# Eight seven-product sets instead of six in the down stages of a macaron decoder layer, with a set's sums two half slots later in VectorE's order

## The chip, the cores and the metric

The kernel runs on one core of a Trainium2 chip. The metric is the device time of one execution, in microseconds, as the median of three runs. All matrix work is on TensorE (PE), rounding to the multiplication format on ScalarE (ACT), remainders and sums on VectorE (DVE), a few powers and copies through DRAM on GpSimd (POOL); SyncE (SP) issues the loads of the weights.

## The reference

One layer: `x = x + 0.5 * norm(SwiGLU_1(norm(x)))`, an attention mixer, and a second SwiGLU block of the same form. All is float32, 256 rows, 2048 columns. What matters here is the feed-forward block, which occurs twice:

```
def swiglu(h, w_in, w_out):
    gu = h @ w_in                      # 256 x 2048 @ 2048 x 11008
    g, u = jnp.split(gu, 2, axis=-1)
    return (jax.nn.silu(g) * u) @ w_out   # 256 x 5504 @ 5504 x 2048
```

The last product, `a @ w_out` with `a = silu(g) * u`, is the *down stage*. There are two of them, one for each feed-forward block.

## The kernel before

**Numbers in two parts.** Each weight tile `raw` arrives in float32. ACT rounds it into `w_hi` (L1063), DVE makes the remainder `w_lo = raw - w_hi` (L1641). The activations are split in the same way into `a_hi` and `a_lo`. A *block product* is one tile of 128 rows of `a` (128 x 128) times 128 x 512 of weights. It takes three matmuls of 512 columns: hi times hi (L703), hi times lo (L704), lo times hi (L705).

**Slots and half slots.** A down stage works on two *column pairs* one after the other, each of two groups of 512 output columns (`par` 0 and 1). Within a column pair `DOWN_SLOTS` lists slots by hand; every slot is one of four places in the ring `raw` and is handled in two *half slots*. A half slot is the unit of all three engines: ACT makes its `w_hi` (up to 128 x 1024), DVE its `w_lo`, PE its products. `w_hi` and `w_lo` have four places each, one per half slot, so ACT may write half slot s only when PE has done half slot s-4 (`act.wait_ge(multiplied, s - 3)`). ACT and DVE run three half slots ahead in program order (`LEAD`): step p of either handles half slot p+3.

- A *standard slot* (`STD`) holds four 128-row tiles of the weights of one column group. Each of its half slots has 4 block products (2 tiles by 2 row halves of `a`). The slots (0, 10) and (1, 10) hold only three tiles, so their second half has 2.
- A *set* takes 256 rows of weights in both column groups, that is 2 x 2 blocks against 2 x 2 blocks of `a`, and needs seven block products instead of eight. It fills two slots, `SET_RAW` and `SET_SUMS`, four half slots that this text calls R1, R2, S1 and S2, with 2, 2, 2 and 1 products. R1 uses the raw weights as they came; R2 needs the third result of the sums of weights, S1 and S2 the others. DVE makes these sums with three instructions (L1633 to L1635, in `down_split`): 128 x 1024, 128 x 512, 128 x 512. ACT waits for them (`set_sums`) before R2's `w_hi`.

On the other side, a *combination* of `a` is needed for each two sets (a group, `DOWN_GROUPS`): DVE joins hi and lo again (L1508, two instructions), makes four sums (L1515 to L1518), ACT rounds them (L1112), DVE makes the remainder (L1522). `make_sets` gives these three parts. Groups 0 and 1 are made in the stage before; group 2 in the first column pair of the down stage, by hooks: `hooks[p]` runs ahead of step p on its engine. In the same place the last tiles of `a` are split (`rest_of_a`, L1529).

**Order of the work.** PE goes through the slots in the order of the list. The last four half slots of a column pair are standard ones. In the second column pair they are worked by row half (`SKEW`): all products of rows 0 to 127 first, then those of rows 128 to 255, so that norm and residual of the first rows run on the other engines beside the second. After the first down stage the mixer's first projection follows, after the second the output.

Of the kernel before, what the change touches and what calls it, by code (L numbers as in the profile page):

```python
# [90 lines left out]
    return len(FAST_PAIRS) * k + len([f for f in FAST_PAIRS if f < i])  # L91


DOWN_GROUPS = 3
DOWN_SETS = 2 * DOWN_GROUPS
SET_RAW, SET_SUMS = range(4, 6)

# [1 line left out]
def down_slots():  # L99

    s = iter(range(DOWN_SETS))

    def both():
        n = next(s)
        return [(SET_RAW, n), (SET_SUMS, n)]

    def std(*parts):
        return [(STD, (par, 4 * i, min(4, FT - 4 * i))) for par, i in parts]
    return (std((0, 3), (0, 4), (1, 3)) + both() + std((0, 5)) + both() + std((1, 4), (0, 6)) + both() + std((1, 5))
            + both() + std((0, 7), (1, 6)) + both() + std((0, 8)) + both() + std((1, 7), (1, 8))  # L110
            + std((0, 9), (0, 10), (1, 9), (1, 10)))


DOWN_SLOTS = down_slots()
# [8 lines left out]
def down_kind(r):  # L123

    return DOWN_SUBS[r] if r < len(DOWN_SUBS) else (STD, (0, 0, 4), r % 2)
# [90 lines left out]
def layer_kernel(nc, x, ffn1_norm_pre, ffn1_w_in, ffn1_w_out, ffn1_norm_post, mix_norm_pre, w_in,  # L216
                 diff_lambda, diff_subln, swa_sinks, w_branch_diff, w_branch_swa, w_out,
                 mix_norm_post, ffn2_norm_pre, ffn2_w_in, ffn2_w_out, ffn2_norm_post, out):
    with ExitStack() as ctx:
# [9 lines left out]
        def sb(name, shape, dt, at):  # L229
# [40 lines left out]
                  for m in range(MT)]  # L270
        assert 4 * FAST * P + (MT + 1) * CW <= FT * SEQ - spare
        places = [(r_x, r_x + 16 * FAST * P), (r_x + 32 * FAST * P, r_x + 48 * FAST * P),
                  (r_h + 4 * HALF, r_h + 4 * HALF + 16 * FAST * P)]
        assert len(places) == DOWN_GROUPS
        set_hi = [sb(f"set_hi{g}", [P, 4, 2, P], F32R, hi) for g, (hi, _) in enumerate(places)]
        set_raw = [sb(f"set_raw{g}", [P, 4, 2, P], F32, lo) for g, (_, lo) in enumerate(places)]
# [332 lines left out]
        def _(pe):  # L609
# [158 lines left out]
            def down_sets(b8, f, uses, turn_first=None):  # L768

                def from_set(c, s):  # L770
                    g = s // 2
                    return set_hi[g][:, c, s % 2, :], set_lo[g][:, c, s % 2, :]

                def parts(r):

                    kind, arg, half = DOWN_SUBS[r]
                    if kind == STD:
                        par, k, tiles = arg
                        return [(par, m, from_a(k + 2 * half + i, m), i) for m in range(MT)
                                for i in range(down_blocks(r))]  # L780
                    if kind == SET_RAW and half == 0:
                        return [(0, 0, from_a(2 * arg + 1, 0), 0), (2, 0, from_a(2 * arg, 0), 1)]
                    if kind == SET_RAW:
                        return [(0, 1, from_a(2 * arg + 1, 1), 0), (1, 0, from_set(3, arg), 1)]
                    if half == 0:
                        return [(2, 1, from_set(0, arg), 0), (2, 2, from_set(2, arg), 1)]
                    return [(2, 3, from_set(1, arg), 0)]

                def ready(t, p):

                    kind, arg, half = DOWN_SUBS[p]
                    if p == 0:
                        pe.wait_ge(acc_free[0], 2 * (uses[0] + t))
                    if p == 2 * DOWN_SLOTS.index((STD, (1, 12, 4))):
                        pe.wait_ge(acc_free[1], 2 * (uses[1] + t))
                    if kind == STD and t == 0 and half == 0:
                        pe.wait_ge(a_ready, 2 * ((PAIRS + 1) * f + arg[1] // 4 + 1))
                    if kind == SET_RAW and half == 0:
                        if t == 0:
                            pe.wait_ge(set_ready, DOWN_GROUPS * f + arg // 2 + 1)  # L800
                        if arg == 0 and 2 * f + t > 0:
                            pe.wait_ge(partial_out, 2 * f + t)

                for t in range(2):
                    todo = [(p, part) for p in range(DOWN_LEN) for part in parts(p)]
                    if t:
                        late = [x for x in todo if x[0] >= DOWN_LEN - SKEW]
                        todo = todo[:-len(late)] + [x for m in range(MT) for x in late if x[1][1] == m]
                    where = [part[:2] for _, part in todo]
                    for n, (p, (group, m, lhs, i)) in enumerate(todo):  # L810
                        s = 8 * b8 + t * DOWN_LEN + p
                        skewed = t == 1 and p >= DOWN_LEN - SKEW
                        if n == 0 or todo[n - 1][0] != p:
                            if turn_first and skewed and m == 1 and p == DOWN_LEN - 2:
                                turn_first()
                            if not (skewed and m):
                                ready(t, p)
                                pe.wait_ge(lo_ready, s + 1)
                        o = tp[:, m, :] if group == 2 else acc[:, group, m, :]
                        mm = block(o, lhs, s, i, CW, n == where.index((group, m)), (group, m) not in where[n + 1:])  # L820
                        if n + 1 == len(todo) or todo[n + 1][0] != p:
                            if not skewed or m:
                                mm.then_inc(multiplied, 1)
                            elif p == DOWN_LEN - 1:
                                mm.then_inc(tile0_done, 1)
# [178 lines left out]
        def _(act):  # L1004
# [109 lines left out]
            def round_a(k, i):  # L1114
                act.wait_ge(blocks_in, 64 * ((PAIRS + 1) * k + i + 1))
                for m in range(MT):
                    nc.scalar.activation(pair_tiles(a_hi, i, m), landed(i, m), ACT.Copy).then_inc(a_hi_ready, 1)
# [43 lines left out]
            def down_sets(b8, f, uses, g_d, after):  # L1161
                k = 2 * f
                act.wait_ge(multiplied, 8 * b8)
                act.dma_start(gain[:], g_d[0:1, :].partition_broadcast(P)).then_inc(gain_in, 16)

                def copy_first(t):
                    act.wait_ge(multiplied, 8 * b8 + t * DOWN_LEN + SHARED_END)
                    nc.scalar.activation(y[0][:, 2 * t * CW:(2 * t + 1) * CW], tp[:, 0, :], ACT.Copy)\
                        .then_inc(first_copied, 1)

                def square_y(n, m):
                    act.wait_ge(acc_free[n % 2], 2 * (uses[n % 2] + n // 2) + m + 1)
                    square(Q_Y[k] + 2 * n + m, y[m][:, n * CW:(n + 1) * CW], ssq[:, m, n:n + 1])

                end = DOWN_LEN - SKEW
                hooks = {12: lambda: round_a(f, PAIRS), 16: lambda: round_sets(f, DOWN_GROUPS - 1),
                         SHARED_END: lambda: copy_first(0), end + 1: lambda: (square_y(0, 0), square_y(0, 1)),
                         DOWN_LEN + 1: lambda: (square_y(1, 0), square_y(1, 1)),
                         DOWN_LEN + SHARED_END: lambda: copy_first(1),
                         DOWN_LEN + end + 1: lambda: (square_y(2, 0), square_y(2, 1), square_y(3, 0))}  # L1180
                if after is not None:
                    hooks[2 * DOWN_LEN - 1] = lambda: piece_parts(after)(0, 1)
                for p in range(2 * DOWN_LEN):
                    if p in hooks:
                        hooks[p]()
                    down_split(b8, f, p)
                square_y(3, 1)
# [170 lines left out]
        def _(dve):  # L1358
# [139 lines left out]
            def make_sets(f, g):  # L1498

                def join():  # L1500
                    dve.wait_ge(a_ready, 2 * ((PAIRS + 1) * f + g + 1))
                    if g < DOWN_GROUPS - 1:
                        dve.wait_ge(stage_ready, 2 * fast_count(f, PAIRS))
                        if f:
                            dve.wait_ge(x_saved, 16)
                    for m in range(MT):
                        v = slice(m * P, (m + 1) * P)
                        ins = nc.vector.tensor_tensor(joined[g // 2][m][:], a_hi[:, 4 * g:4 * g + 4, v].bitcast(F32),  # L1508
                                                      a_lo[:, 4 * g:4 * g + 4, v].bitcast(F32), ALU.add)
                    link(ins)  # L1510
# [111 lines left out]

            def down_split(b8, f, p):
                s = 8 * b8 + p + LEAD
                kind, arg, half = down_kind(p + LEAD + 1)
                if kind == SET_RAW and half == 0:
                    g = (s + 1) // 2
                    x, v = raw[:, g % 4], raw[:, (g + 1) % 4]
                    dve.wait_ge(raw_in[g % 4], 16 * (g // 4 + 1))
                    dve.wait_ge(raw_in[(g + 1) % 4], 16 * ((g + 1) // 4 + 1))  # L1630
# [13 lines left out]
            def down_sets(b8, f, uses, factor):  # L1644
# [41 lines left out]
                def first_row():  # L1686
# [3 lines left out]
                    add(3, 0)  # L1690
                    post_var(0)
                    scale_y(3, 0)
                sets = make_sets(f, DOWN_GROUPS - 1)

                def join():
                    dve.wait_ge(multiplied, 8 * b8)
                    sets[1]()
                end, n8 = DOWN_LEN - SKEW, DOWN_LEN
                (a0, b0), (a1, b1) = partials(0), partials(1)
                hooks = {13: lambda: rest_of_a(f, PAIRS), 14: join, 15: sets[2], 18: sets[4],  # L1700
                         SHARED_END + 1: a0, SHARED_END + 2: b0, end: lambda: both(0, end),
                         end + 2: lambda: (scale_y(0, 0), scale_y(0, 1)),
                         n8: lambda: both(1, n8), n8 + 2: lambda: (scale_y(1, 0), scale_y(1, 1)),
# [279 lines left out]
```

## Time and profile before

| | |
|---|---|
| time before, median of 3 | 2019.49 us (2019.32 to 2019.75) |
| the profiled execution's own time | 2019.31 us |
| its span, first to last instruction | 2017.2 us |
| PE busy | 1989.1 us, 99% of the span |
| DVE busy | 1468.5 us, 73% |
| ACT busy | 1072.2 us, 53% |
| weights and the rest read from HBM | 404.65 MB |

The profiled execution is one of the kind that was timed; its time is 2.1 us more than its span. Matmuls overlap, so a matmul's own duration (0.39 us) says little and the distance of two starts says what one costs. A gap on PE shows as a longer distance. The first down stage runs from 475.2 us to 706 us of the span, the second from 1779 us to 2007.5 us. The mean granted TensorE clock of the core is 0.999.

### The profile page before, as it was taken

To read this page: it belongs to the slowest core of one execution; us is meant where nothing else is said; L and a number is where in the kernel's file an instruction comes from. 1 tells how busy PE (TensorE), PEld (TensorE's weight loads), DVE (VectorE), ACT (ScalarE), POOL (GpSimd) and SP (SyncE) were. 2 spreads that over 40 slices of the span, in tenths; PEclk is the share of its full clock that TensorE was granted. 3 is DMA by queue.
4 is the path that set the end of the run, shared out by engine and by line. 5 is a ranking of instruction groups with operands and counts; after the bars stand their busy time and mean duration, and the time that the engine had idled before them with its cause. 6 is when DMAs were issued, how large, how long until landed. Compare 5 with 4: busy or idle time off the path is not lost.

```text
span 2017.2 us, 23520 instructions
## 1 busy us (share of the span) xinstructions
PE 1989.1 (99%) x9082; PEld 1645.5 (82%) x9082; DVE 1468.5 (73%) x1692; ACT 1072.2 (53%) x1384; POOL 90.0 (4%) x149
## 2 busy tenths in 40 slices
PE   8999999999999999999999999999999999999998
PEld 6888888888788778888888888878888888888886
DVE  6788888767868674556655565587888887678676
ACT  6555555545545454445555554465555564455453
POOL 0000000000000000000100000000000001000000
PEclk9999999999999999999999999999999999999999
DMA  6777777767566655554544456557777777666564
GB/s 236 236 241 235 238 229 240 245 201 235 188 214 232 218 167 188 172 188 162 167 153 160 158 186 218 189 188 232 236 240 231 240 234 253 201 222 217 182 238 148
DMA packets 204345, 421.56 MB, mean 209 GB/s; under 512 B 9505, under 2 KB 18002, under 8 KB 203090
## 3 DMA queue, kind: packets, MB, share of 16 engines
q1 hardware_dynamic: 195794, 388.16, 58.1%
q0 software_dynamic: 7984, 28.84, 5.0%
q10 hardware_dynamic: 464, 3.15, 0.4%
q8 instruction: 68, 1.11, 0.2%
q14 instruction: 35, 0.29, 0.0%
HBM read 404.65 MB, written 15.47 MB: 208 GB/s over the span
## 4 chain that ended last, share of the span: by engine, by line
PE 60%; DVE 2%; ACT 1%; issue 1%; DVEq 0%; POOLq 0%; POOL 0%; ACTq 0%
PE acc L630 9%; PE acc L632 9%; PE acc L631 9%; PE acc L703 8%; PE acc L705 8%; PE acc L704 8%; PE tp L705 2%; PE tp L703 2%; PE tp L704 2%; PE tp L657 1%; PE tp L930 1%; PE tp L904 1%; PE tp L914 1%; DVE w_lo L1374 0%; DVE raw L1633 0%
## 5 line engine op out<-in xcount | busy, mean ns | idle before, releaser
L1039 ACT ACTIVATE w_hi<-raw 128x1024 fp32r<-128x1024 f32 (+1 forms) x400 | 404.1, 1023 | 314.5 <-PE acc L705 212.1
L1407 DVE TENSOR_TENSOR w_lo<-raw,w_hi 128x1024 fp32r<-128x1024 f32 (+1 forms) x400 | 465.1, 1177 | 137.2 <-ACT w_hi L1039 134.7
L1374 DVE TENSOR_TENSOR w_lo<-raw,w_hi 128x1024 fp32r<-128x1024 f32 x219 | 266.4, 1224 | 243.9 <-ACT w_hi L1017 243.5
L703 PE MATMUL acc<-w_hi,h_hi 128*128 128x512 f32 (+1 forms) x928 | 354.3, 382 | 0.7 <-DVE w_lo L1407 0.7
L705 PE MATMUL acc<-w_hi,h_lo 128*128 128x512 f32 (+1 forms) x928 | 354.0, 382 | 0.0
L704 PE MATMUL acc<-w_lo,h_hi 128*128 128x512 f32 (+1 forms) x928 | 354.0, 381 | 0.0
L1017 ACT ACTIVATE w_hi<-raw 128x1024 fp32r<-128x1024 f32 x219 | 228.7, 1055 | 205.0 <-PE acc L632 203.4
L1063 ACT ACTIVATE w_hi<-raw 128x1024 fp32r<-128x1024 f32 (+1 forms) x221 | 219.7, 998 | 204.7 <-PE acc L705 162.1
L1641 DVE TENSOR_TENSOR w_lo<-raw,w_hi 128x1024 fp32r<-128x1024 f32 (+1 forms) x221 | 248.9, 1145 | 102.1 <-ACT w_hi L1063 100.9
L630 PE MATMUL acc<-w_hi,h_hi 128*128 128x512 f32 x736 | 294.0, 399 | 10.4 <-DVE w_lo L1374 6.3
L632 PE MATMUL acc<-w_hi,h_lo 128*128 128x512 f32 x736 | 287.9, 391 | 0.0
L631 PE MATMUL acc<-w_lo,h_hi 128*128 128x512 f32 x736 | 287.2, 390 | 0.0
L703 PE MATMUL acc<-w_hi,a_hi 128*128 128x512 f32 x544 | 213.3, 392 | 1.4 <-DVE w_lo L1641 0.5
L704 PE MATMUL acc<-w_lo,a_hi 128*128 128x512 f32 x544 | 211.8, 389 | 0.0
L705 PE MATMUL acc<-w_hi,a_lo 128*128 128x512 f32 x544 | 211.7, 389 | 0.0
L703 PEld LDWEIGHTS acc<-w_hi,h_hi 128*128 128x128 f32 x928 | 174.2, 188 | 33.3 <-DVE w_lo L1407 1.5
L705 PEld LDWEIGHTS acc<-w_hi,h_lo 128*128 128x128 f32 x928 | 174.2, 188 | 31.3
L704 PEld LDWEIGHTS acc<-w_lo,h_hi 128*128 128x128 f32 x928 | 174.2, 188 | 31.1
L630 PEld LDWEIGHTS acc<-w_hi,h_hi 128*128 128x128 f32 x736 | 138.8, 189 | 40.3 <-issue 10.4
L632 PEld LDWEIGHTS acc<-w_hi,h_lo 128*128 128x128 f32 x736 | 138.6, 188 | 30.0
L631 PEld LDWEIGHTS acc<-w_lo,h_hi 128*128 128x128 f32 x736 | 139.0, 189 | 27.1
L703 PEld LDWEIGHTS acc<-w_hi,a_hi 128*128 128x128 f32 x544 | 102.1, 188 | 27.9 <-DVE w_lo L1641 7.1
(194 smaller groups left out, 2322.5 us busy)
## 6 DMA issues: line engine op xcount, KB each, us to landing
raw<-in_ffn_w_in SPq DMA_DIRECT2D x126, 1024.0 KB, 5.1
raw<-in_w_in SPq DMA_DIRECT2D x68, 1024.0 KB, 5.2
raw<-in_ffn_w_out SPq DMA_DIRECT2D x56, 1024.0 KB, 5.1
raw<-in_ffn_w_in SPq DMA_DIRECT2D x68, 512.0 KB, 4.4
raw<-in_ffn_w_out SPq DMA_DIRECT2D x48, 512.0 KB, 5.2
raw<-in_w_out SPq DMA_DIRECT2D x16, 1024.0 KB, 5.1
raw<-in_ffn_w_in SPq DMA_DIRECT2D x16, 768.0 KB, 4.5
bounce<-blocks POOLq DMA_DIRECT2D x20, 512.0 KB, 3.7
```

Of the source, the lines that this page charges most:

```text
L630: nc.tensor.matmul(o, xh, wh, start=first, stop=False)
L631: nc.tensor.matmul(o, xh, wl, start=False, stop=False)
L632: mm = nc.tensor.matmul(o, xl, wh, start=False, stop=last)
L703: nc.tensor.matmul(o[:, 0:width], x[0], wh, start=first, stop=False)
L704: nc.tensor.matmul(o[:, 0:width], x[0], wl, start=False, stop=False)
L705: return nc.tensor.matmul(o[:, 0:width], x[1], wh, start=False, stop=last)
L1017: nc.scalar.activation(w_hi[:, s % 4], raw[:, g % 4, s % 2 * 2:s % 2 * 2 + 2], ACT.Copy)\
L1039: nc.scalar.activation(w_hi[:, s % 4, 0:n], raw[:, g % 4, s % 2 * 2:s % 2 * 2 + n], ACT.Copy)\
L1063: nc.scalar.activation(w_hi[:, s % 4, 0:n], raw[:, g % 4, s % 2 * 2:s % 2 * 2 + n], ACT.Copy)\
L1374: nc.vector.tensor_tensor(w_lo[:, s % 4], raw[:, g % 4, s % 2 * 2:s % 2 * 2 + 2], w_hi[:, s % 4].bitcast(F32), ALU.subtract).then_inc(lo_r ...
L1407: nc.vector.tensor_tensor(w_lo[:, s % 4, 0:n], raw[:, g % 4, s % 2 * 2:s % 2 * 2 + n], w_hi[:, s % 4, 0:n].bitcast(F32), ALU.subtract).the ...
L1641: nc.vector.tensor_tensor(w_lo[:, s % 4, 0:n], raw[:, g % 4, s % 2 * 2:s % 2 * 2 + n], w_hi[:, s % 4, 0:n].bitcast(F32), ALU.subtract).the ...
```

## The change

The number of groups goes from 3 to 4, so eight sets instead of six in each column pair, over the weight rows of tiles 0 to 15. Two standard slots less remain. The list of slots is written anew: before, the sets lie with one and two standard slots between them in turn; now with one between any two, and the seventh and eighth have the short slot (1, 10) between them. The sums of a set were made by DVE ahead of `w_lo` of the half slot before R1; now ahead of `w_lo` of R2. Group 3's combination comes into the first column pair too, and the hooks lie at other steps.

```
-DOWN_GROUPS = 3
+DOWN_GROUPS = 4
@@ down_slots
-    return (std((0, 3), (0, 4), (1, 3)) + both() + std((0, 5)) + both() + std((1, 4), (0, 6)) + both() + std((1, 5))
-            + both() + std((0, 7), (1, 6)) + both() + std((0, 8)) + both() + std((1, 7), (1, 8))
-            + std((0, 9), (0, 10), (1, 9), (1, 10)))
+    return (std((0, 4), (0, 5), (1, 4)) + both() + std((1, 5)) + both() + std((0, 6)) + both() + std((1, 6))
+            + both() + std((0, 7)) + both() + std((1, 7)) + both() + std((0, 8)) + both() + std((1, 10)) + both()
+            + std((0, 9), (0, 10), (1, 8), (1, 9)))
@@ places of the combinations
-                  (r_h + 4 * HALF, r_h + 4 * HALF + 16 * FAST * P)]
+                  (r_h + 4 * HALF, r_h + 4 * HALF + 16 * FAST * P), (r_h + 2 * HALF, r_h + 10 * HALF)]
@@ scalar, down_sets
-                hooks = {12: lambda: round_a(f, PAIRS), 16: lambda: round_sets(f, DOWN_GROUPS - 1),
+                hooks = {10: lambda: round_a(f, PAIRS), 20: lambda: round_sets(f, 2), 32: lambda: round_sets(f, 3),
@@ vector, down_split
-                kind, arg, half = down_kind(p + LEAD + 1)
-                if kind == SET_RAW and half == 0:
-                    g = (s + 1) // 2
+                kind, arg, half = down_kind(p + LEAD)
+                if kind == SET_RAW and half == 1:
+                    g = s // 2
@@ vector, down_sets
-                hooks = {13: lambda: rest_of_a(f, PAIRS), 14: join, 15: sets[2], 18: sets[4],
+                hooks = {11: lambda: rest_of_a(f, PAIRS), 16: join, 17: sets[2], 22: sets[4], 28: more[1], 29: more[2], 34: more[4],
```

VectorE in the first column pair before the change, from the standard slot ahead of the third set (`w_lo` rows are one half slot each; a 128x512 one is S2):

```order
L1529 TENSOR_TENSOR a_lo<-blocks,a_hi 128x3x128 x2
L1641 TENSOR_TENSOR w_lo<-raw,w_hi 128x1024
L1508 TENSOR_TENSOR joined_0_85<-a_hi,a_lo 128x512
L1508 TENSOR_TENSOR joined_1_86<-a_hi,a_lo 128x512
L1641 TENSOR_TENSOR w_lo<-raw,w_hi 128x1024
L1515 TENSOR_TENSOR set_raw_79<-joined_0_85,joined_1_86 128x256
L1516 TENSOR_TENSOR set_raw_79<-joined_1_86 128x256
L1517 TENSOR_TENSOR set_raw_79<-set_raw_79,joined_0_85 128x256
L1518 TENSOR_TENSOR set_raw_79<-joined_0_85,set_raw_79 128x256
L1641 TENSOR_TENSOR w_lo<-raw,w_hi 128x1024
L1633 TENSOR_TENSOR raw<-raw 128x1024
L1634 TENSOR_TENSOR raw<-raw 128x512
```

VectorE at the third set of the changed kernel: three `w_lo` (T1 and T2 of the standard slot, and R1), then the join, the set's sums, R2's `w_lo`, the four sums of the combination, and S1's `w_lo`:

```order
L1641 TENSOR_TENSOR w_lo<-raw,w_hi 128x1024 x3
L1508 TENSOR_TENSOR joined_0_88<-a_hi,a_lo 128x512
L1508 TENSOR_TENSOR joined_1_89<-a_hi,a_lo 128x512
L1633 TENSOR_TENSOR raw<-raw 128x1024
L1634 TENSOR_TENSOR raw<-raw 128x512
L1635 TENSOR_TENSOR raw<-raw 128x512
L1641 TENSOR_TENSOR w_lo<-raw,w_hi 128x1024
L1515 TENSOR_TENSOR set_raw_80<-joined_0_88,joined_1_89 128x256
L1516 TENSOR_TENSOR set_raw_80<-joined_1_89 128x256
L1517 TENSOR_TENSOR set_raw_80<-set_raw_80,joined_0_88 128x256
L1518 TENSOR_TENSOR set_raw_80<-joined_0_88,set_raw_80 128x256
L1641 TENSOR_TENSOR w_lo<-raw,w_hi 128x1024
```

The join stood three steps ahead of the sums of a set and now stands directly ahead of them; the combination's four sums now come between the `w_lo` of R2 and of S1. The same rows stand once more in each first column pair, for group 3 at the fifth set. In the changed kernel the set after it has the remainder of the combination directly ahead of its sums:

```order
L1641 TENSOR_TENSOR w_lo<-raw,w_hi 128x512
L1641 TENSOR_TENSOR w_lo<-raw,w_hi 128x1024 x3
L1522 TENSOR_TENSOR set_lo_84<-set_raw_80,set_hi_76 128x1024
L1633 TENSOR_TENSOR raw<-raw 128x1024
L1634 TENSOR_TENSOR raw<-raw 128x512
L1635 TENSOR_TENSOR raw<-raw 128x512
L1641 TENSOR_TENSOR w_lo<-raw,w_hi 128x1024 x2
```

VectorE at a set of the second column pair, where no hooks lie, before the change, from the sums of one set to the `w_lo` of T1 behind it:

```order
L1633 TENSOR_TENSOR raw<-raw 128x1024
L1634 TENSOR_TENSOR raw<-raw 128x512
L1635 TENSOR_TENSOR raw<-raw 128x512
L1641 TENSOR_TENSOR w_lo<-raw,w_hi 128x1024 x4
L1641 TENSOR_TENSOR w_lo<-raw,w_hi 128x512
L1641 TENSOR_TENSOR w_lo<-raw,w_hi 128x1024
```

And in the changed kernel, where the first row is T1, T2 and R1:

```order
L1641 TENSOR_TENSOR w_lo<-raw,w_hi 128x1024 x3
L1633 TENSOR_TENSOR raw<-raw 128x1024
L1634 TENSOR_TENSOR raw<-raw 128x512
L1635 TENSOR_TENSOR raw<-raw 128x512
L1641 TENSOR_TENSOR w_lo<-raw,w_hi 128x1024 x2
L1641 TENSOR_TENSOR w_lo<-raw,w_hi 128x512
```

The sums stood ahead of four full `w_lo` (T2, R1, R2, S1) and stand now between R1's and R2's.

Nothing else of the order changes on VectorE there; ACT's order of `w_hi` stays half slot by half slot. On PE the down stages and the gate and up stages, which share lines 703 to 705, have 5904 matmuls in the program text instead of 5928.

## Rows read from the trace of the kernel before

**Rows 1.** Page, part 1: busy time of each engine, share, count.

```profile
PE 1989.1 (99%) x9082; PEld 1645.5 (82%) x9082; DVE 1468.5 (73%) x1692; ACT 1072.2 (53%) x1384; POOL 90.0 (4%) x149
```

**Rows 2.** Waits from 470 to 700 us, the weight load's: total, times, longest.

```profile
PEld acc L703 <- DVE w_lo L1641: 3.9, 7, 0.9
```

**Rows 3.** Timeline of PE, first down stage: start us, duration, instruction.

```profile
495.64 0.39 PE L703 MATMUL tp<-w_hi,set_hi 128*128 128x512 f32 x1
...
496.32 0.39 PE L703 MATMUL acc<-w_hi,a_hi 128*128 128x512 f32 x1
...
498.82 0.39 PE L705 MATMUL acc<-w_hi,a_lo 128*128 128x512 f32 x1
499.28 0.50 PE L703 MATMUL acc<-w_hi,a_hi 128*128 128x512 f32 x1
499.62 0.40 PE L704 MATMUL acc<-w_lo,a_hi 128*128 128x512 f32 x1
```

**Rows 4.** Timeline of VectorE, the same stretch; in brackets idle time before.

```profile
494.28 1.23 DVE L1641 TENSOR_TENSOR w_lo<-raw,w_hi 128x1024 fp32r<-128x1024 f32 x1 [1.10 <-ACT w_hi L1063]
495.42 1.22 DVE L1633 TENSOR_TENSOR raw<-raw 128x1024 f32<-128x1024 f32 x1
...
497.40 0.69 DVE L1635 TENSOR_TENSOR raw<-raw 128x512 f32<-128x512 f32 x1
498.01 4.62 DVE L1641 TENSOR_TENSOR w_lo<-raw,w_hi 128x1024 fp32r<-128x1024 f32 x4
503.06 0.69 DVE L1641 TENSOR_TENSOR w_lo<-raw,w_hi 128x512 fp32r<-128x512 f32 x1 [0.42 <-ACT w_hi L1063]
503.66 1.02 DVE L1529 TENSOR_TENSOR a_lo<-blocks,a_hi 128x384 fp32r<-128x384 f32 x2
```

**Rows 5.** Timeline of ScalarE, the same stretch.

```profile
493.18 1.06 ACT L1063 ACTIVATE w_hi<-raw 128x1024 fp32r<-128x1024 f32 x1 [0.73 <-PE tp L705]
...
495.93 1.06 ACT L1063 ACTIVATE w_hi<-raw 128x1024 fp32r<-128x1024 f32 x1 [0.38 <-PE tp L705]
498.12 2.26 ACT L1063 ACTIVATE w_hi<-raw 128x1024 fp32r<-128x1024 f32 x2 [1.14 <-DVE raw L1635]
```

**Rows 6.** Timeline of PE, the longest gap of the first down stage.

```profile
514.82 0.39 PE L705 MATMUL acc<-w_hi,a_lo 128*128 128x512 f32 x1
515.70 0.50 PE L703 MATMUL acc<-w_hi,a_hi 128*128 128x512 f32 x1 [0.49 <-DVE w_lo L1641]
```

**Rows 7.** Timeline of VectorE, second down stage: one combination of `a`.

```profile
1810.17 1.29 DVE L1508 TENSOR_TENSOR joined<-a_hi,a_lo 128x512 f32<-128x512 f32 x2
1811.49 1.23 DVE L1641 TENSOR_TENSOR w_lo<-raw,w_hi 128x1024 fp32r<-128x1024 f32 x1
1812.63 0.42 DVE L1515 TENSOR_TENSOR set_raw<-joined,joined 128x256 f32<-128x256 f32 x1
...
1814.22 1.22 DVE L1641 TENSOR_TENSOR w_lo<-raw,w_hi 128x1024 fp32r<-128x1024 f32 x1
...
1820.22 1.22 DVE L1522 TENSOR_TENSOR set_lo<-set_raw,set_hi 128x1024 fp32r<-128x1024 f32 x1
1821.35 2.95 DVE L1641 TENSOR_TENSOR w_lo<-raw,w_hi 128x1024 fp32r<-128x1024 f32 x3
```

**Rows 8.** Timeline of PE behind the first down stage.

```profile
706.15 0.39 PE L705 MATMUL acc<-w_hi,a_lo 128*128 128x512 f32 x1
708.11 0.47 PE L630 MATMUL acc<-w_hi,h_hi 128*128 128x512 f32 x1 [1.57 <-issue]
```

**Rows 9.** Timelines of PE and VectorE, end of the second down stage.

```profile
2007.29 0.39 PE L705 MATMUL acc<-w_hi,a_lo 128*128 128x512 f32 x1
...
2008.48 0.68 DVE L1666 TENSOR_TENSOR y<-y,acc 128x512 f32<-128x512 f32 x1
```

**Rows 10.** SyncE's loads of `raw` from 475 to 570 us.

```profile
DMA to landing us min/median/max: 4.5/5.1/8.0
```

**Rows 11.** Page, part 2: granted TensorE clock in 40 slices, in tenths.

```profile
PEclk9999999999999999999999999999999999999999
```

More of the change, by code:

```diff
@@ L793, in ready @@
                         pe.wait_ge(acc_free[0], 2 * (uses[0] + t))
-                    if p == 2 * DOWN_SLOTS.index((STD, (1, 12, 4))):
+                    if p == 2 * DOWN_SLOTS.index((STD, (1, 16, 4))):
                         pe.wait_ge(acc_free[1], 2 * (uses[1] + t))
@@ L1501, in join @@
                     dve.wait_ge(a_ready, 2 * ((PAIRS + 1) * f + g + 1))
-                    if g < DOWN_GROUPS - 1:
+                    if g < 2:
                         dve.wait_ge(stage_ready, 2 * fast_count(f, PAIRS))
@@ L1692, in first_row @@
                     scale_y(3, 0)
-                sets = make_sets(f, DOWN_GROUPS - 1)
+                sets, more = make_sets(f, 2), make_sets(f, 3)
                 def join():
```

## The prediction

> **What bounds the kernel now.** I read the busy time first: PE is busy 99% of the span, VectorE 73% [rows 1]. So matmuls taken away count in full, as long as PE stays fed, and VectorE looks as if it had room. A mean over stages does not tell that, so I read the waits of the down stages next. In the first one the weight load waits seven times for `w_lo` of L1641 [rows 2]. The timeline of PE shows what one such wait costs. Matmuls start every 0.227 us: the three of S2's one block product take 496.32 - 495.64 = 0.68 us [rows 3]. At 499.28 a start comes 0.46 us after the last, and the next again after 0.34 instead of 0.227. One stall costs 0.23 + 0.11 = 0.35 us. The 0.11 is a restart that every stall pays. VectorE's timeline shows the reason [rows 4]: the sums of the second set begin at 495.42, ahead of T2's `w_lo`, which begins at 498.01 and so ends at 499.24, just later than PE wants it. This happens at a set with a single standard slot ahead of it. There are three such per column pair, six per stage. The seventh wait is the long one, 0.88 us from start to start at 515.70 [rows 6], where the join of group 2 lies ahead of the sums: 0.65 + 0.11 = 0.77. Stalls today: 6 x 0.35 + 0.77 = 2.87 in the first stage, 6 x 0.35 = 2.1 in the second (its join is no burden worth counting), 4.97 together.
>
> **What is taken away.** Two sets more in two column pairs of two stages are 8 block products less, 24 matmuls: 24 x 0.227 = -5.44 us. The Trainium skill (TensorE: Matmul & The Clock Gate, Back-to-back issue gap) gives about 131 ns for a 512-column matmul in a sustained stream of loads and matmuls, by which the saving would be 3.1 us, an estimate from that page. The trace's 0.227 us for these shapes decides against it.
>
> A second gain lies at the end of each stage. The last skewed half slots had 7 products per row half and have 8, because the short slot is not among them. The first rows' norm and residual run beside the second row half. Behind the first stage PE waits 1.96 us from start to start for what follows from them [rows 8]; at the end of the second VectorE begins its next step at 2008.48, later than PE's last start at 2007.29 [rows 9]. One product more beside it hides 0.68 us, at each end: -1.36 us, between 0 and that. I take all of it, since a chain on VectorE ends last at both places.
>
> **What the new order costs.** The question is when R2's `w_lo` is ready. `w_hi` has four places, so ACT may make R1's only when PE has done the half slot four before it. With one standard slot between sets that is S1 of the set before. From there the chain is:
>
> PE's end of S1 (= start of S2, 495.64) to ACT's start, 495.93: 0.29; R1's `w_hi` 1.06 [rows 3, 5]; to VectorE 0.04 (493.18 + 1.06 to 494.28); R1's `w_lo` 1.14 to the next instruction's start; the sums, 495.42 to 498.09, 2.67; to ACT 0.03 (498.12); R2's `w_hi` 1.06; to VectorE 0.04; R2's `w_lo` 1.23; to PE 0.05 (499.24 to 499.28) [rows 3 to 5]. Sum 7.61 us.
>
> PE's work in that time is S2, T1, T2 and R1, 1 + 4 + 4 + 2 = 11 products, 7.48 us. PE stalls 0.13 us. In the old order this chain did not exist, since the sums were made long before R1's `w_lo`; VectorE only lost time for T2. Now VectorE idles while R2's `w_hi` is made, ACT idles during the sums, and whatever stands ahead of the sums on VectorE adds in full to the chain. That gives, set by set:
>
> - First set: four half slots before R1 lies a standard one, PE has 14 products, 9.5 us. No stall.
> - A plain set: 0.13.
> - Second set, first column pair: 0.13, and `rest_of_a`, 1.02 us [rows 4], between the `w_lo` of R2 and S1. From R2's `w_lo` start, S1's is ready at 1.14 + 1.02 + 1.23 + 0.05 = 3.44; PE wants it after 1.28 + two products + restart = 2.75. Stall 0.69.
> - Third and fifth set, first column pair: the join, 1811.49 - 1810.17 = 1.32 [rows 7], directly ahead of the sums: 0.13 + 1.32 = 1.45. The four sums, 1814.22 - 1812.63 = 1.59, ahead of S1's `w_lo`: 1.14 + 1.59 + 1.23 + 0.05 - 2.75 = 1.26.
> - Fourth and sixth, first column pair: the remainder of the combination, 1821.35 - 1820.22 = 1.13, ahead of the sums: 1.26.
> - Seventh: plain, 0.13.
> - Eighth: the short slot ahead of it has 6 products instead of 8, PE's work is 6.12 us: 1.49.
>
> First column pair: 0.13 + 0.69 + 2 x (1.45 + 1.26) + 2 x 1.26 + 0.13 + 1.49 = 10.38 us in 10 stalls. Second, without hooks: 6 x 0.13 + 1.49 = 2.27 in 7. With 17 restarts of 0.11 = 1.87 that is 14.5 us per stage, 29.0 for both.
>
> Other parts cost nothing. The new group's rounding on ACT (1.06 us for 128 x 1024) falls into its idle time during sums. Loads: VectorE frees a place of `raw` with T2's `w_lo`, and the set one period later needs it at R1's `w_hi`. Between lie R1's `w_lo` 1.14, sums 2.6, ACT 1.1, R2, S1 1.14 each, S2 0.60 (503.06 to 503.66), T1 1.14 [rows 4]: 8.9 us, against a landing of 5.1 us, 8.0 at the longest [rows 10]. A late one would cost what lies above 8.9. The gaps do not lower the clock: it is at 9 tenths or more in all 40 slices, the upper of the two levels, although PE stood for most of 1.96 us in one gap [rows 8, 11].
>
> **Sum.** 29.0 - 4.97 - 5.44 - 1.36 = +17.3 us on the profiled execution's 2019.31: 2036.6. The median before is 2019.49, 0.2 higher, which I leave out.
>
> **Bounds.** The 7.61 is a sum of ten terms read to 0.01, against 7.48. If it is 0.13 or more shorter, the eight plain stalls of a stage go with their restarts and the six others that carry the chain lose 0.13: 2 x (8 x 0.24 + 6 x 0.13) = 5.4 less, 2031. If it is 0.1 longer, 14 stalls of a stage grow: +2.8; with nothing gained at the stages' ends +1.36; 2041.
>
> **The rivals.**
> *The opposite: the stalls of today go, and no new ones come.* The sums no longer hold up T2's `w_lo`, the cause of all of today's short stalls [rows 3, 4], and VectorE has room [rows 1]. Then -5.44 - 4.97 - 1.36 = -11.8, 2007.5. This decides if the chain plus the join (7.61 + 1.32) fits into 7.48, so it needs R2's `w_hi` not to wait for sums that stand behind R1's `w_lo`. The code has that wait, and ACT's start at 498.12, 0.03 after the sums [rows 4, 5], shows that it bites.
> *The move does nothing for good or bad; each close set costs what it costs today.* 28 close sets x 0.35 = 9.8, less 4.97; a second join per stage at 0.42 more (0.77 - 0.35), 0.8; less 5.44 and 1.36: -1.1, 2018.2. It would need the chain to be hidden except for one restart.
> *Loads become late as well.* Closer sets leave less slack than before, 8.9 against 8.0. If every close set waited 0.2 us more, 28 x 0.2 = 5.6: 2042. Against it: stalls on VectorE give the loads more time, and no load ended a wait in the stretch of before.
>
> **How the numbers follow.** Closed chain, as forecast: 0.85; loads too: 0.06; nothing: 0.05; opposite: 0.04. This kernel's measurement can tell about 0.2%, 4 us, from no change; the forecast is 0.86%. Slower takes the first two, 0.91; the third is same, 0.05; the fourth faster, 0.04. The range, 2030 to 2042, takes in both bounds of the chain and the late loads; what is left out, 0.09, lies below.
>
> **What would show it.** In the profile after: 24 PE instructions less (9058). Waits of the weight load for L1641 from 7 to about 17 per stage. ACT's L1063 waiting for L1635 for about 2.7 us at each of 16 sets per stage. In the second column pair gaps of 0.36 us (0.13 + 0.227) from start to start at R2 of a plain set, 1.7 us at the eighth. In the first, 1.7 us at R2 and 1.5 at S1 of the third and fifth set. What follows the first stage begins later by about 14.5 - 2.9 - 2.7 - 0.7 = 8.2 us. Wrong would be: gaps at T2 as today, gaps at R2 with a load as their releaser, or a chain that starts at another half slot than S1, as where ACT is held longer than PE.

## The result and the profile after

The changed kernel takes 2037.93 us (median, 2037.40 to 2038.39) against 2019.53 us: 1.0092 of the time before, with an interval of 1.0079 to 1.0104. That is 18.4 us slower; the forecast was 2036.6.

The page of the changed kernel, busy times and granted clock, against [rows 1] and [rows 11]:

```profile
PE 1991.0 (98%) x9058; PEld 1641.1 (81%) x9058; DVE 1510.3 (74%) x1746; ACT 1080.1 (53%) x1402; POOL 90.6 (4%) x149
...
PEclk9999999999999999999999999999999999999999
```

The 24 matmuls are gone, yet the span grew from 2017.2 to 2036.1 us. Nothing in these means says where. The waits of the first down stage do; they answer to [rows 2]. From 475 to 708 us, total, times, longest:

```profile
PEld acc L703 <- DVE w_lo L1641: 13.6, 14, 2.4
PEld tp L703 <- DVE w_lo L1641: 3.4, 3, 1.5
```

There are 17 waits instead of 7. ScalarE's view of the same stretch names what is late behind them:

```profile
ACT w_hi L1063 <- DVE raw L1635: 66.9, 16, 5.9
ACT w_hi L1063 <- PE acc L705: 33.3, 34, 1.7
```

ScalarE waits for the sums of every one of the 16 sets; before it did so seven times in the same stretch, for 7.6 us together. The timelines of VectorE and ScalarE show a plain set of the second column pair, to be held against [rows 4, 5]:

```profile
621.30 1.23 DVE L1641 TENSOR_TENSOR w_lo<-raw,w_hi 128x1024 fp32r<-128x1024 f32 x1 [0.21 <-ACT w_hi L1063]
622.44 1.22 DVE L1633 TENSOR_TENSOR raw<-raw 128x1024 f32<-128x1024 f32 x1
623.69 0.69 DVE L1634 TENSOR_TENSOR raw<-raw 128x512 f32<-128x512 f32 x1
624.42 0.69 DVE L1635 TENSOR_TENSOR raw<-raw 128x512 f32<-128x512 f32 x1
626.24 5.31 DVE L1641 TENSOR_TENSOR w_lo<-raw,w_hi 128x1024 fp32r<-128x1024 f32 x5 [1.13 <-ACT w_hi L1063]
```

```profile
620.20 1.06 ACT L1063 ACTIVATE w_hi<-raw 128x1024 fp32r<-128x1024 f32 x1 [0.37 <-PE tp L705]
625.14 3.58 ACT L1063 ACTIVATE w_hi<-raw 128x1024 fp32r<-128x1024 f32 x4 [3.88 <-DVE raw L1635]
```

Read them as one chain: R1's `w_hi` at 620.20, R1's `w_lo` at 621.30, sums from 622.44 to 625.11, R2's `w_hi` at 625.14, R2's `w_lo` at 626.24. In it the two engines never work at the same time: ScalarE stands 3.88 us, then VectorE 1.13. PE receives R2's `w_lo` 0.12 us late:

```profile
627.17 0.39 PE L705 MATMUL tp<-w_hi,a_lo 128*128 128x512 f32 x1
627.52 0.51 PE L703 MATMUL acc<-w_hi,a_hi 128*128 128x512 f32 x1
627.86 0.40 PE L704 MATMUL acc<-w_lo,a_hi 128*128 128x512 f32 x1
...
688.73 0.39 PE L705 MATMUL tp<-w_hi,a_lo 128*128 128x512 f32 x1
690.43 0.50 PE L703 MATMUL acc<-w_hi,a_hi 128*128 128x512 f32 x1 [1.31 <-DVE w_lo L1641]
```

The distance is 0.35 us at the plain set and 1.70 at the eighth, which has the short slot ahead. The third set of the second down stage, where the join and the combination's sums lie:

```profile
1828.03 0.39 PE L705 MATMUL tp<-w_hi,a_lo 128*128 128x512 f32 x1
1829.69 0.50 PE L703 MATMUL acc<-w_hi,a_hi 128*128 128x512 f32 x1 [1.27 <-DVE w_lo L1641]
...
1830.95 0.40 PE L705 MATMUL acc<-w_hi,set_lo 128*128 128x512 f32 x1
1832.42 0.49 PE L703 MATMUL tp<-w_hi,set_hi 128*128 128x512 f32 x1 [1.07 <-DVE w_lo L1641]
```

1.66 us at R2 and 1.47 at S1. The second down stage took 2026.82 - 1789.15 = 237.67 us on PE from first to last start, before 227.91, thus 9.76 more. Its forecast part was 14.5 - 2.1 - 2.7 = 9.7.

The first stage took 716.51 - 475.11 = 241.40 us instead of 230.95, 10.45 more, where 14.5 - 2.9 - 2.7 = 8.9 was forecast. Of the 1.5 us of excess 1.3 lie at one place:

```profile
514.02 0.39 PE L705 MATMUL tp<-w_hi,a_lo 128*128 128x512 f32 x1
516.38 0.50 PE L703 MATMUL acc<-w_hi,a_hi 128*128 128x512 f32 x1 [1.97 <-DVE w_lo L1641]
...
517.32 0.63 PE L703 MATMUL acc<-w_hi,set_hi 128*128 128x512 f32 x1
517.74 0.63 PE L704 MATMUL acc<-w_lo,set_hi 128*128 128x512 f32 x1
518.17 0.63 PE L705 MATMUL acc<-w_hi,set_lo 128*128 128x512 f32 x1
```

The same gap as at 1829.69 is 2.36 us here, and behind it matmuls start 0.43 us apart instead of 0.227. VectorE's join took 1.68 us here and 1.29 at group 3, 26 us later; the first row is the five `w_lo` ahead of the join:

```profile
503.95 5.71 DVE L1641 TENSOR_TENSOR w_lo<-raw,w_hi 128x1024 fp32r<-128x1024 f32 x5
509.58 1.68 DVE L1508 TENSOR_TENSOR joined<-a_hi,a_lo 128x512 f32<-128x512 f32 x2
...
535.32 1.29 DVE L1508 TENSOR_TENSOR joined<-a_hi,a_lo 128x512 f32<-128x512 f32 x2
```

The granted clock by stretches says the rest:

```profile
514.00:516.38 2.38, 0.41 (x2) 0.00 (x0) 1.28 (x2) 2.37 (x3) 0.00 (x0) 1.00 0.01 3
517.00:520.50 3.50, 3.19 (x8) 2.06 (x7) 3.43 (x5) 2.49 (x3) 0.00 (x0) 0.51 0.00 0
521.00:524.00 3.00, 3.00 (x15) 2.46 (x14) 2.35 (x3) 1.06 (x1) 0.00 (x0) 1.00 0.85 330
```

(Columns: stretch and length; busy time and count on PE, weight load, VectorE, ScalarE and GpSimd; granted clock; DMA share; GB/s.) After the gap PE ran at the lower of its two levels, 1.2 GHz, until about 520.5.

The stage ends gave what was forecast. Behind the first stage PE starts 1.28 us after its last matmul, before 1.96 [rows 8]:

```profile
716.51 0.39 PE L705 MATMUL acc<-w_hi,a_lo 128*128 128x512 f32 x1
717.79 0.47 PE L630 MATMUL acc<-w_hi,h_hi 128*128 128x512 f32 x1 [0.89 <-issue]
```

At the end of the second, VectorE's step starts 0.52 us after PE's last start, before 1.19 [rows 9]:

```profile
2026.82 0.39 PE L705 MATMUL acc<-w_hi,a_lo 128*128 128x512 f32 x1
2027.34 0.68 DVE L1666 TENSOR_TENSOR y<-y,acc 128x512 f32<-128x512 f32 x1
```

So the span grew by 10.45 - 0.68 + 9.76 - 0.67 = 18.9 us, and that is all of its growth.

### The profile page after: what moved, and what is told of

Its sections match the earlier page's. It is cut to its first block, busy times and chain, and to the rows that moved or that the text cites. A ratio compares the mean times of both kernels' runs of the same rounds, so it can differ in the third digit from the quotient of the medians.

```text
span 2036.1 us, 23586 instructions
## 1 busy us (share of the span) xinstructions
PE 1991.0 (98%) x9058; PEld 1641.1 (81%) x9058; DVE 1510.3 (74%) x1746; ACT 1080.1 (53%) x1402; POOL 90.6 (4%) x149
## 4 chain that ended last, share of the span: by engine, by line
PE 59%; DVE 3%; ACT 1%; issue 1%; DVEq 0%; POOLq 0%; POOL 0%; ACTq 0%
PE acc L630 9%; PE acc L632 9%; PE acc L631 9%; PE acc L703 8%; PE acc L704 7%; PE acc L705 7%; PE tp L703 2%; PE tp L705 2%; PE tp L704 2%; PE tp L657 1%; PE tp L930 1%; ACT w_hi L1063 1%; PE tp L904 1%; DVE w_lo L1641 1%; PE tp L914 0%
## 5 line engine op out<-in xcount | busy, mean ns | idle before, releaser
L1407 DVE TENSOR_TENSOR w_lo<-raw,w_hi 128x1024 fp32r<-128x1024 f32 (+1 forms) x400 | 465.3, 1178 | 137.2 <-ACT w_hi L1039 134.7
L1641 DVE TENSOR_TENSOR w_lo<-raw,w_hi 128x1024 fp32r<-128x1024 f32 (+1 forms) x237 | 260.3, 1134 | 77.4 <-ACT w_hi L1063 76.7
L703 PE MATMUL acc<-w_hi,a_hi 128*128 128x512 f32 x496 | 196.4, 396 | 15.4 <-DVE w_lo L1641 15.4
L705 PE MATMUL acc<-w_hi,a_lo 128*128 128x512 f32 x496 | 193.6, 390 | 0.0
L704 PE MATMUL acc<-w_lo,a_hi 128*128 128x512 f32 x496 | 193.4, 390 | 0.0
L703 PEld LDWEIGHTS acc<-w_hi,a_hi 128*128 128x128 f32 x496 | 93.1, 188 | 44.7 <-DVE w_lo L1641 26.5
```

Source lines behind the costliest of these rows:

```text
L703: nc.tensor.matmul(o[:, 0:width], x[0], wh, start=first, stop=False)
L704: nc.tensor.matmul(o[:, 0:width], x[0], wl, start=False, stop=False)
L705: return nc.tensor.matmul(o[:, 0:width], x[1], wh, start=False, stop=last)
L1407: nc.vector.tensor_tensor(w_lo[:, s % 4, 0:n], raw[:, g % 4, s % 2 * 2:s % 2 * 2 + n], w_hi[:, s % 4, 0:n].bitcast(F32), ALU.subtract).the ...
L1641: nc.vector.tensor_tensor(w_lo[:, s % 4, 0:n], raw[:, g % 4, s % 2 * 2:s % 2 * 2 + n], w_hi[:, s % 4, 0:n].bitcast(F32), ALU.subtract).the ...
```

## The experiments

Every ratio is to the kernel before, timed on the same chip: 2019.47 us for the first four experiments, 2019.24 for the last four. Of each kernel one execution was traced, and the gaps and clocks below are of that one.

**Sums back in the old place.** Eight sets, new slots and hooks.

```
-                kind, arg, half = down_kind(p + LEAD)
-                if kind == SET_RAW and half == 1:
-                    g = s // 2
+                kind, arg, half = down_kind(p + LEAD + 1)
+                if kind == SET_RAW and half == 0:
+                    g = (s + 1) // 2
```

> The changed kernel with one part undone: VectorE makes a set's sums ahead of T2's w_lo again, as before; eight sets, slots and hooks stay as changed. My theory (the closed chain S1 done, R1's w_hi, R1's w_lo, sums, R2's w_hi, R2's w_lo costs the time): the chain opens, each set with one standard slot ahead costs 0.35 us as it did before (7 per column pair, 28 in all: 9.8 us), the hooks of the first column pair some 1.7 us per stage more, so stalls of about 13.2 us in all instead of the 4.97 of before: 2019.5 + 13.2 - 5.0 - 5.4 - 1.4 = 2021 us (2019 to 2023). Rival one (the place of the sums is nothing; VectorE has too much to do with eight sets): as the changed kernel, 2036 to 2039. Rival two (the combinations' hooks cost it all): still above 2030.

Measured 2023.43 us, 1.0022 (1.0013 to 1.0032). Undoing this one part takes away 14.5 of the 18.4 us, so both rivals fall. It is 2.4 above my number and just outside my range. Most gaps are the 0.46 us that were forecast, but in the second column pairs four are longer, by 0.66, 0.80, 0.60 and 0.18 us, 2.2 together. Two other errors nearly cancel: only six sets per column pair stall, not seven (the eighth, behind the short slot, does not), which is 1.4 us less, and the hooks cost about 5 us instead of 3.4. VectorE's timeline at one of the four longer gaps:

```profile
631.98 1.23 DVE L1641 TENSOR_TENSOR w_lo<-raw,w_hi 128x1024 fp32r<-128x1024 f32 x1 [1.09 <-ACT w_hi L1063]
633.77 1.23 DVE L1633 TENSOR_TENSOR raw<-raw 128x1024 f32<-128x1024 f32 x1 [0.56 <-DMA raw<-in_ffn_w_out]
```

The sums wait for the set's load. That occurs at three sets (1.8 us in all on VectorE), each 8 to 10 us behind the start of one of GpSimd's loads of `x` (624.26, 646.02 and 1931.75); the longest landing of a load of `raw` from 600 to 690 us is 8.2 us. At the fourth, the shortest of the longer gaps, the sums begin at 1961.18, 1.32 us behind the start of T1's `w_lo` at 1959.86 where 1.15 is usual, and 9.1 us behind such a load of `x` (1952.06). The 0.17 us fit the gap, but the view names nothing for so short a wait. That the loads of `x` make the others late is not shown, since no run moved them. With sets this close and the sums this early, the slack of the loads is used up. With the later sums of the changed kernel neither VectorE nor ScalarE waits for a load of `raw` in either down stage.

**The kernel before with only the sums moved.** Its edit is the reverse of the one above, on six sets.

> The kernel before with only the move of the sums: six sets, old slots, old hooks, sums between R1's and R2's w_lo. My theory: the chain closes at the three sets per column pair that have one standard slot ahead (0.12 us each and a restart of 0.11); in the first column pair rest_of_a and the join with its sums add about 0.5 and 2.6 us at the third and fourth set. Stalls 4.8 us per stage, 9.5 in all, against 4.97: 2024 us (2022 to 2026). Rival one (the move by itself does no harm): 2019.5, within 1. Rival two (the move costs the whole rise, whatever the number of sets): 2035 or more.

Measured 2026.14 us, 1.0032 (1.0020 to 1.0044). The move alone costs 6.7 us on six sets, 2.1 more than my number and just outside my range. The long gaps, 2.58 and 2.37 us from start to start, lie at R2 of the third set of the first column pairs (I had it at the fourth), where the combination's remainder stands directly ahead of the sums and ScalarE's rounding of the combination had held back the `w_hi` before them. Behind both the clock fell, as the stretches from the gap on show:

```profile
520.00:523.00 3.00, 0.81 (x4) 0.47 (x3) 1.88 (x3) 2.88 (x4) 0.00 (x0) 1.00 0.02 8
523.00:526.50 3.50, 3.50 (x10) 2.72 (x10) 2.89 (x4) 1.65 (x2) 0.00 (x0) 0.54 0.24 57
1827.00:1830.00 3.00, 1.02 (x5) 0.51 (x5) 1.88 (x3) 2.74 (x4) 0.00 (x0) 1.00 0.00 0
1830.00:1833.50 3.50, 3.50 (x11) 2.72 (x10) 3.00 (x4) 1.79 (x2) 0.00 (x0) 0.58 0.20 43
```

Some 15 matmuls at 0.43 us instead of 0.227 are about 3 us in the traced execution, more than the whole excess, so the other stalls must be somewhat smaller than I reckoned. The part that the clock makes was not run by itself.

**A full slot ahead of the eighth set.**

```
-            + both() + std((0, 7)) + both() + std((1, 7)) + both() + std((0, 8)) + both() + std((1, 10)) + both()
-            + std((0, 9), (0, 10), (1, 8), (1, 9)))
+            + both() + std((0, 7)) + both() + std((1, 7)) + both() + std((0, 8)) + both() + std((1, 8)) + both()
+            + std((0, 9), (0, 10), (1, 9), (1, 10)))
```

> The changed kernel with (1, 8) as the slot between the seventh and eighth set, and (1, 9), (1, 10) as the last two. My theory: PE's work beside the chain of the eighth set grows from 9 to 11 products, so the gap at its R2 falls from 1.7 us to 0.35 us in all four column pairs (-5.44 us); the last four half slots have 7 products per row half again, so the two stage ends lose 0.68 us each (+1.36): 2037.9 - 4.1 = 2033.8 us (2033 to 2035). Rival one (short slot is not what the eighth set waits for): 2037.9 to 2039.3. Rival two (stage ends gain nothing from the eighth product): 2032.5.

Measured 2033.79 us, 1.0070 (1.0057 to 1.0084), as forecast. PE's timeline at R2 of the eighth set of the second column pair has a distance of 0.34 us instead of 1.70:

```profile
689.54 0.39 PE L705 MATMUL tp<-w_hi,a_lo 128*128 128x512 f32 x1
689.88 0.50 PE L703 MATMUL acc<-w_hi,a_hi 128*128 128x512 f32 x1
```

The gap behind the first down stage is 1.97 us again. Both terms, the short slot's and the stage end's, have their forecast sizes. The traced execution was the slowest of the five, 2034.78 us; in it PE's matmuls ran at the lower clock until about 524.6, in the changed kernel until 520.5.

**Sums one half slot later than before, instead of two.** They stand behind T2's `w_lo` and ahead of R1's.

```
-                if kind == SET_RAW and half == 1:
+                if kind == SET_RAW and half == 0:
```

> The changed kernel with the sums one half slot later than before instead of two: ahead of R1's w_lo, behind T2's. My theory: R2's w_hi is made beside R1's w_lo, so VectorE does not idle for it, and T2's w_lo is not held up; the chain is open. Stalls only where the combination's four sums stand ahead of S1's w_lo, 1.3 us and a restart, twice per stage, 5.8 us in all: 2019.5 + 5.8 - 5.0 - 5.4 - 1.4 = 2013.5 us (2012 to 2016), faster than both. Rival (VectorE is simply full with eight sets closely spaced, wherever the sums are): 2025 or more.

Measured 2013.23 us, 0.9969 (0.9957 to 0.9981): faster than both kernels, with one digit of the changed one altered. So VectorE is not too full for eight sets. The weight load waits for L1641 in the whole run:

```profile
PEld tp L703 <- DVE w_lo L1641: 6.0, 4, 1.5
PEld acc L703 <- DVE w_lo L1641: 1.5, 7, 0.5
```

The first row's four, of up to 1.5 us, are S1 of the third and fifth sets, where the combination's four sums stand ahead, as forecast.

**The same with the hooks moved apart.**

```
-                hooks = {11: lambda: rest_of_a(f, PAIRS), 16: join, 17: sets[2], 22: sets[4], 28: more[1], 29: more[2], 34: more[4],
+                hooks = {10: lambda: rest_of_a(f, PAIRS), 1: join, 2: sets[2], 5: sets[4], 18: more[1], 25: more[2], 30: more[4],
```

ScalarE's hooks go to 9, 4 and 27.

> The changed kernel with the sums one half slot later than before (ahead of R1's w_lo) and the combination hooks moved apart: group 2's at steps 1, 2 and 5, group 3's at 18, 25 and 30, the last split of a one step earlier. My theory: the open chain and hooks that each fall where VectorE has slack leave no stall in either down stage: 2019.5 - 5.0 (stalls of before) - 5.4 (24 matmuls) - 1.4 (stage ends) = 2007.7 us (2007 to 2009.5), 5.5 below the kernel with the hooks as changed. Rival (VectorE's total work in the first column pair is what stalls there, hooks can only move it): 2012 to 2013.

Measured 2007.60 us, 0.9941 (0.9928 to 0.9955). This is the best version: 11.6 us below the kernel before, 30 below the changed one. No weight load in either down stage waits for `w_lo` any more; from 475 to 690 us this is all that the view has for it:

```profile
PEld acc L703 <- issue: 0.4, 1, 0.4
```

Its timelines of VectorE and ScalarE at a set of the second column pair, to be held against those of the changed kernel above:

```profile
626.71 2.53 DVE L1641 TENSOR_TENSOR w_lo<-raw,w_hi 128x1024 fp32r<-128x1024 f32 x2 [0.99 <-ACT w_hi L1063]
629.16 1.22 DVE L1633 TENSOR_TENSOR raw<-raw 128x1024 f32<-128x1024 f32 x1
630.41 0.69 DVE L1634 TENSOR_TENSOR raw<-raw 128x512 f32<-128x512 f32 x1
631.14 0.69 DVE L1635 TENSOR_TENSOR raw<-raw 128x512 f32<-128x512 f32 x1
631.75 2.44 DVE L1641 TENSOR_TENSOR w_lo<-raw,w_hi 128x1024 fp32r<-128x1024 f32 x2
```

```profile
628.36 1.06 ACT L1063 ACTIVATE w_hi<-raw 128x1024 fp32r<-128x1024 f32 x1 [0.38 <-PE tp L705]
631.86 2.01 ACT L1063 ACTIVATE w_hi<-raw 128x1024 fp32r<-128x1024 f32 x2 [2.44 <-DVE raw L1635]
```

R1's `w_hi` (628.36) is made beside T2's `w_lo` and the sums, R2's (631.86) beside R1's `w_lo` (631.75). VectorE goes on without a gap. ScalarE still waits 2.44 us for the sums, and PE does not notice.

**The kernel before with the sums one half slot later.** One condition and one index changed, six sets.

> The kernel before with only this: sums ahead of R1's w_lo instead of T2's; six sets, old slots and hooks. My theory: the eleven to thirteen short stalls of before go (T2's w_lo is not held up), one of about 1 us stays or comes per stage at the combination in the first column pair: 2019.5 - 5.0 + 2.0 to 2.6 = 2016.8 us (2016 to 2018). Rival (the short stalls of before came from somewhere else than the sums, such as the loads): 2019.5.

Measured 2015.66 us, 0.9982 (0.9973 to 0.9991), 3.6 us faster. The short stalls of before came from the sums ahead of T2's `w_lo`. The stalls that stay are shorter than I reckoned, and the time lies just below my range; one wait of 1.0 us is left in the first down stage, and one gap of 0.57 us in the second.

**GpSimd's distance tables later.**

```
-                    distances()
                     x_again(B8, 0, x_d)
+                    distances()
```

> The changed kernel with GpSimd's making of the distance tables moved behind its two loads of x, out of the first column pair of the first down stage. There the gap at the third set is 2.36 us, 0.7 longer than in the second stage, and the next matmuls run at the lower clock, about 0.2 us slower each for about 8. My theory: GpSimd's work slows VectorE's join and w_lo, the longer gap is what the clock falls after; both go: gap 1.67, clock 1.00, 2.2 us less: 2035.7 us (2035 to 2036.5). Rival (GpSimd has nothing to do with it; the first stage's gap is longer for its own reasons): 2037.9.

Measured 2037.09 us, 1.0088 (1.0074 to 1.0102), some 0.8 below the changed kernel (0.6 if each is held against its own kernel before) where I expected 2.2, and outside my range. The two intervals overlap, so the times alone show no gain; the traces show both mechanisms. The join ran in 1.29 us, the five `w_lo` ahead of it in 5.38 instead of 5.71, and the clock stayed up:

```profile
504.20 5.38 DVE L1641 TENSOR_TENSOR w_lo<-raw,w_hi 128x1024 fp32r<-128x1024 f32 x5
509.50 1.29 DVE L1508 TENSOR_TENSOR joined<-a_hi,a_lo 128x512 f32<-128x512 f32 x2
```

```profile
516.00:521.00 5.00, 3.95 (x16) 2.94 (x17) 4.93 (x8) 3.61 (x5) 0.00 (x0) 1.00 0.07 9
```

The gap at R2 is 515.90 - 514.26 = 1.64 us, and the 0.72 that it lost are the 0.39 of the join and the 0.33 of the five `w_lo`. From PE's last start ahead of the gap to R2's start of the next set it took 528.86 - 514.26 = 14.60 us, in the changed kernel 529.93 - 514.02 = 15.91. So 1.3 us came back in this place. I had priced the clock at eight matmuls of 0.2 us, but S1 waits for VectorE there anyway, and its gap grew from 0.94 to 1.44 us when the matmuls ahead ran fast. The tables also cost 0.2 us where they lie now: a gap of 0.54 instead of 0.34 at 668.68.

**Hooks moved apart, sums as changed.** The hooks of the best version on the changed kernel.

> The changed kernel with its sums where it has them (ahead of R2's w_lo) and only the combination hooks moved, to steps 1, 2, 5, 18, 25, 30 as in the other kernel of this call. My theory: the closed chain leaves VectorE almost no slack, so hooks cost nearly their length wherever they are; what they save is that none stands directly ahead of the sums in full: stalls about 10.8 us per stage instead of 14.4, 2019.5 + 21.6 - 11.7 = 2029.4 us (2027 to 2032). Rival (the hooks' places were the mistake, not the sums' place): 2017 or less.

Measured 2029.00 us, 1.0048 (1.0033 to 1.0064). Better places for the hooks win 8.9 us under the closed chain, and it stays 9.8 above the kernel before. The place of the sums is the larger part.

## Why the prediction was right

**The matmuls taken away, -5.44.** Count and pitch (the distance from start to start) were as read: 24 less, 0.227 us apart.

**The closed chain.** This was the core of it and held set by set: distances of 0.34 to 0.35 us at plain sets (forecast 0.36), 1.70 at the eighth (1.7), in the second stage 1.66 and 1.47 at the third set (1.7 and 1.5) and 1.67 and 1.46 at the fifth, 17 waits per stage (17). That the plain 0.13 us, the difference of 7.61 and 7.48, came out to 0.01 was partly luck, since ten terms read to 0.01 can be off by 0.05 together; the chain itself was not luck. That the sums' place is what makes it was shown by undoing it (-14.5 us), by making it alone (+6.7), and by moving the sums by one half slot only (-24.7).

**The hooks.** In the second stage they cost what was said, within 0.05 us each, except `rest_of_a`, whose stall is 0.58 us instead of 0.69: each stands inside the chain. With the open chain and spread they cost nothing that can be seen; with the open chain and their places as changed they cost about 5.6 us (2013.23 against 2007.60).

**Stage ends, -1.36.** 0.68 and 0.67 measured; the kernel with the old end gave the first back.

**The old stalls, -4.97.** Confirmed by the kernel of six sets with sums one half slot later, which lost 3.7 us of them.

**What was mis-sized.** The first stage's part was 8.9 and is 10.45 us; these 1.5 us are the whole distance of the traced execution, 2038.09, from 2036.6. In "third and fifth set" I took the join from [rows 7], of the second stage. In the first, GpSimd makes its distance tables at that time; this made the join 0.4 us longer and the `w_lo` ahead of it 0.3 us together, so the gap was 2.36 us, and behind it the clock fell. The trace of before had the longer join in its own first stage, where the tables are made too, and the prediction does not use it:

```profile
505.99 1.58 DVE L1508 TENSOR_TENSOR joined<-a_hi,a_lo 128x512 f32<-128x512 f32 x2
```

The sentence that gaps do not lower the clock, drawn from one of 1.96 us, was wrong for this one. The 2.7 us of ScalarE's wait for the sums was too small: the idle time is 3.88, since it begins at the end of R1's `w_hi` and holds R1's `w_lo` too. No term of the sum rested on it.

**The rivals.** Late loads did not occur in the changed kernel. They are real with sums in the old place, and so that is what the move does buy; one half slot later buys it as well, since the best version has no wait of VectorE for a load, and one of 0.4 us on ScalarE in the first down stage. "The move does nothing" fell with the first two runs. The opposite, 2007.5, was the right price for stalls that all go: the best version measured 2007.60.

## What to carry to other kernels

When two engines hand a tile back and forth ahead of a third, add up the longest chain between two events of the third engine and compare it with the third's work in between; an engine at 74% can be the bound if its waits close such a loop. Work that produces input for another engine belongs ahead of an instruction that covers the other's time, not directly ahead of the one that waits for its result: one half slot was worth 24.7 us here. Put extra work where the loop is open, and look again at the loads when work moves earlier.

## What the runs showed of the hardware

**The clock after a gap.** After gaps of 2.34 to 2.58 us from start to start PE's granted clock fell from 2.4 to 1.2 GHz (the rows of 0.51, 0.54 and 0.58 above) and matmuls started 0.43 us apart instead of 0.227. This happened in three of the ten kernels traced: the changed one, the one with a full slot, and the kernel before with only the sums moved, there in both stages. After gaps of 1.67 and 1.91 us, and after one of 2.02 to 2.07 behind the first down stage of every kernel, it stayed at 1.00. Where between these the limit lies, and whether it is the same in every execution, no run shows. The Trainium skill (TensorE: Matmul & The Clock Gate, Why this matters for your kernels) says that idle gaps between bursts of matmuls bring the clock down. The trace agrees with that, but not with the page's size of such a gap, which is larger than any of these; what was measured here holds.

**VectorE beside GpSimd.** The two instructions of the join took 1.68 us together while GpSimd made its tables and 1.29 without, the same instructions at the same place in the program; the five `w_lo` ahead of them took 5.71 and 5.38 us. The Trainium skill (GPSIMD Engine Reference, Architecture) says that GpSimd reads and writes SBUF through ports that it shares with VectorE; the trace agrees with it, but which access was in the way is not shown.
